# Router scores from un-normalised rows, constant products on TensorE ahead of two waits, and the convolution's first rows normalised tile by tile

## The edit

1. The items hT transpose x itself instead of the normalised rows, once x is updated, and are drained with one plain copy per half tile. The router weights are scaled beforehand by the norm's amplitude, in place, and the shift's share of the scores is one extra small product of column sums ("shift"). The score is then product times the row's reciprocal root plus that share.
2. The normalised rows are still made, since the gather takes them; they are written to memory later, after each softmax, the last tile's after affT.
3. TensorE runs 4 products of constants (128x512) ahead of the slot product, when the ranking is three rounds from its end and the items before are done, and 6 ahead of each mixture's first transposes. Their results are not used.
4. In the last pair of layer 0's mixture VectorE normalises each row tile for the convolution between the scatter's additions. The list of the convolution's head has the first product after one tile's rows, with the spectra ahead of it, and GpSimd's diagonals start one product later.

Declarations of the new buffers and semaphores are left out of this diff.

```diff
@@ -127,6 +127,8 @@
         o += [(kind, (t, 1), "V")]
+        if t == 1:
+            o += [("shift", (), "V")]
         if t:
@@ -158,9 +160,10 @@

-    o = turn(0) + turn(1) + [("spec", (i, h), "S") for i in range(2) for h in range(2)]
+    spec = [("spec", (i, h), "S") for i in range(2) for h in range(2)]
+    o = turn(0) + spec
     g, a = glu(0, 0)
-    o += [g, a] + turn(2) + [("row", (2, 0), "S"), ("row", (2, 1), "S")]
+    o += [g] + turn(1) + [a] + turn(2) + [("row", (2, 0), "S"), ("row", (2, 1), "S")]
     g, a = glu(0, 1)
@@ -638,6 +646,11 @@
                 return last
+
+            def keep_warm(count):
+
+                for _ in range(count):
+                    nc.tensor.matmul(PS[:, 7, :], ones[:, :], x[:, 0, 0:N], start=True, stop=True)

@@ -725,10 +738,16 @@
                     t, half = args
-                    m = NORM[("n2", int(l))] if kind == "hT" else NORM[("n1", 1)]
-                    pe.wait_ge(xn_ready, m + t + 1)
+                    if kind == "hT":
+                        pe.wait_ge(x_updated, 8 * l + 2 * t + 2)
+                    else:
+                        pe.wait_ge(xn_ready, NORM[("n1", 1)] + t + 1)
+                    rows = x if kind == "hT" else xn
                     for i in range(4):
-                        last = transpose(B[:, i * 128:(i + 1) * 128], xn[:, t, 4 * half + i::K8])
+                        last = transpose(B[:, i * 128:(i + 1) * 128], rows[:, t, 4 * half + i::K8])
+                elif kind == "shift":
+                    pe.wait_ge(shift_ready, 1 + l)
+                    last = nc.tensor.matmul(B[:, 0:EXPERTS], ones[:, :], shift_sums[:, :], start=True, stop=True)
                 elif kind == "logit":
@@ -740,6 +759,8 @@
                 elif kind == "slotT":
+                    pe.wait_ge(ranked, 1 + l)
+                    keep_warm(4)
                     pe.wait_ge(slots_ready, 1 + l)
@@ -1001,6 +1022,7 @@
             def mixture(l):
+                keep_warm(6)
                 turn_rows(l, 0, 0)
@@ -1025,6 +1047,10 @@
                 sc.activation(junk, source, ACT.Square, accum_out=ssq[:, m:m + 1]).then_inc(ssq_ready, 1)
+
+            def save_rows(l, t):
+                act_e.wait_ge(xn_ready, NORM[("n2", l)] + t + 1)
+                act_e.dma_start(xn_dram[l][t * 128:(t + 1) * 128, :], xn[:, t, :]).then_inc(xn_saved, 16)

@@ -1057,6 +1083,8 @@
                       .then_inc(aff_exp_done, 1)
+                    if t < T - 1:
+                        save_rows(l, t)
                     return
@@ -1102,14 +1130,16 @@
                     t, half = args
-                    norm = int(kind == "hT")
-                    if l:
+                    if kind == "hT":
+                        last = sc.activation(hT[:, 4 * half:4 * half + 4, t * 128:(t + 1) * 128],
+                                             B.rearrange("p (k n) -> p k n", k=4), ACT.Copy)
+                    else:
                         act_e.wait_ge(cols_ready, 1)
-                    for i in range(4):
-                        k = 4 * half + i
-                        last = sc.activation(hT[:, k, t * 128:(t + 1) * 128], B[:, i * 128:(i + 1) * 128],
-                                             ACT.Identity, bias=cols[:, l, 3 * norm, 0, k:k + 1],
-                                             scale=amp[:, l, norm, 0, k:k + 1])
+                        for i in range(4):
+                            k = 4 * half + i
+                            last = sc.activation(hT[:, k, t * 128:(t + 1) * 128], B[:, i * 128:(i + 1) * 128],
+                                                 ACT.Identity, bias=cols[:, 1, 0, 0, k:k + 1],
+                                                 scale=amp[:, 1, 0, 0, k:k + 1])
                 elif kind == "affT":
@@ -1123,10 +1153,8 @@
                 last.then_inc(drained_s, 1)
-                if kind == "hT" and args[1] == 1:
-                    t = args[0]
-                    act_e.wait_ge(xn_ready, NORM[("n2", l)] + t + 1)
-                    act_e.dma_start(xn_dram[l][t * 128:(t + 1) * 128, :], xn[:, t, :]).then_inc(xn_saved, 16)
+                if kind == "affT":
+                    save_rows(l, T - 1)
             act_e.wait_ge(cond_in, 32)
@@ -1288,6 +1316,15 @@

+            def fold_router(l):
+
+                r = router[:, l, :, :]
+                chain(v.tensor_tensor(shift_parts[:, :, :], r, cols[:, l, 3, 0, :].unsqueeze(2).to_broadcast([128, K8, EXPERTS]),
+                                      ALU.mult))
+                v.tensor_tensor(r, r, amp[:, l, 1, 0, :].unsqueeze(2).to_broadcast([128, K8, EXPERTS]), ALU.mult)
+                v.tensor_reduce(shift_sums[:, :], shift_parts[:, :, :].rearrange("p k e -> p e k"), AX.X, ALU.add)\
+                 .then_inc(shift_ready, 1)
+
             def choose(l):
@@ -1296,6 +1333,8 @@
                     chain(v.max(top, src))
+                    if r == rounds - 3:
+                        v.tensor_copy(ranked_mark[:, :], minus_half[:, :]).then_inc(ranked, 1)
                     rest = left[r % 2][0:EXPERTS, :]
@@ -1384,26 +1423,37 @@
                     return
-                elif kind in ("hT", "h1T"):
+                elif kind == "hT":
                     t, half = args
-                    norm = int(kind == "hT")
+                    last = v.tensor_copy(hT[:, 4 * half:4 * half + 4, t * 128:(t + 1) * 128],
+                                         B.rearrange("p (k n) -> p k n", k=4))
+                elif kind == "h1T":
+                    t, half = args
                     for i in range(4):
                         k = 4 * half + i
                         last = v.tensor_scalar(hT[:, k, t * 128:(t + 1) * 128], B[:, i * 128:(i + 1) * 128],
-                                               amp[:, l, norm, 0, k:k + 1], cols[:, l, 3 * norm, 0, k:k + 1],
+                                               amp[:, 1, 0, 0, k:k + 1], cols[:, 1, 0, 0, k:k + 1],
                                                ALU.mult, ALU.add)
+                elif kind == "shift":
+                    last = v.tensor_copy(shift_row[:, :], B[:, 0:EXPERTS])
                 elif kind == "logit":

                     t = args[0]
-                    chain(v.reduce_max(aff_cols[:, 0, t:t + 1], B[:, 0:EXPERTS], AX.X))
-                    v.tensor_scalar(shifted[:, t, :], B[:, 0:EXPERTS], aff_cols[:, 0, t:t + 1], None, ALU.subtract)\
+                    m = NORM[("n2", l)] + t
+                    dve.wait_ge(rstd_ready, m + 1)
+                    chain(v.scalar_tensor_tensor(shifted[:, t, :], B[:, 0:EXPERTS], rstd[:, m:m + 1], shift_row[:, :],
+                                                 ALU.mult, ALU.add))
+                    chain(v.reduce_max(aff_cols[:, 0, t:t + 1], shifted[:, t, :], AX.X))
+                    v.tensor_scalar(shifted[:, t, :], shifted[:, t, :], aff_cols[:, 0, t:t + 1], None, ALU.subtract)\
                      .then_inc(drained_v, 1)
-                    if t < T - 1:
-                        normalise(NORM[("n2", l)] + t + 1, xn[:, t + 1, :], x[:, t + 1, :])
+                    if t < T - 2:
+                        normalise(m + 1, xn[:, t + 1, :], x[:, t + 1, :])
                     dve.wait_ge(aff_exp_done, T * l + t + 1)
                     chain(v.reciprocal(aff_cols[:, 2, t:t + 1], aff_cols[:, 1, t:t + 1]))
                     v.tensor_scalar(aff[:, t, :], shifted[:, t, :], aff_cols[:, 2, t:t + 1], None, ALU.mult)\
                      .then_inc(aff_ready, 1)
+                    if t == T - 1:
+                        normalise(m, xn[:, t, :], x[:, t, :])
                     return
@@ -1415,6 +1465,8 @@
                     t, c = args
+                    if (t, c) == (1, 0):
+                        fold_router(1)
                     u = xn[:, t, c * N:(c + 1) * N]
@@ -1517,6 +1569,7 @@
             chain(amplitude(0, 1))
+            fold_router(0)
             for n in range(len(L0), IN_L1):
@@ -1528,11 +1581,20 @@

-            def scattered(g):
-                for i in range(2 * T):
+            def scattered(g, tiles=range(T)):
+                for i in range(2 * tiles[0], 2 * tiles[-1] + 2):
                     dve.wait_ge(scat_filled, g * 8 + i + 1)
                     part = x[:, i // 2, (i % 2) * N:(i % 2 + 1) * N]
                     v.tensor_tensor(part, part, PS[:, 6 + i % 2, :], ALU.add).then_inc(scat_added, 1)
+
+            def scattered_last(l):
+                for t in range(T):
+                    scattered(PAIRS * l + PAIRS - 1, [t])
+                    if l == 0 and t == 0:
+                        amplitude(1, 0)
+                        amplitude(1, 1).then_inc(cols_ready, 1)
+                    elif l == 0:
+                        normalise(NORM[("n1", 1)] + t - 1, xn[:, t - 1, :], x[:, t - 1, :])

@@ -1554,7 +1616,7 @@
                 if not more:
-                    scattered(g)
+                    scattered_last(l)

@@ -1566,11 +1628,8 @@
             mixture(0)
-            amplitude(1, 0)
```

(13 more changed lines are left out.)

## The program it belongs to

```python
h = modulate(rms_norm(x, norm1_g[l]), sh1, sc1)          # h * (1 + scale) + shift
if even: ... y = concatenate([pool, attn]) @ mix_w_out[i]
else:    y = conformer_conv(h, ...)   # (h @ w_pw1 + b) -> GLU -> conv -> layer norm, swish -> @ w_pw2 + b
x = x + g1 * y
h2 = modulate(rms_norm(x, norm2_g[l]), sh2, sc2)
x = x + g2 * expert_choice_moe(h2, router_w[l], exp_wg[l], exp_wu[l], exp_wd[l])

def expert_choice_moe(h, router_w, wg, wu, wd):
    cap = CAPACITY_FACTOR * n // N_EXPERTS                # 64 tokens for each of 16 experts
    aff = softmax((h @ router_w), axis=-1)
    gate, idx = top_k(aff.swapaxes(1, 2), cap)
    xs = h[idx]
    y = einsum('becf,efd->becd', silu(xs @ wg) * (xs @ wu), wd) * gate[..., None]
    return zeros.at[idx].add(y)
```

## Baseline

| | us |
|---|---|
| median of 3 runs | 1650.7 (1650.56 to 1653.14) |
| the profiled execution's own time | 1649.54 |
| its span | 1647.7 |
| PE busy | 1476.7 (90%) |
| DVE busy | 433.6 (26%) |
| ACT busy | 242.7 (15%) |
| mean granted TensorE clock | 0.958 |
| chain that ended last | PE 59%, DMA 34%, DVE 4% |

### One profiled run, no edit

The page is one execution under the profiler, slowest core; times in us unless marked ns, Lnnn a source line. Parts: engine busy times, 40 slices in busy tenths (PEclk is TensorE's granted clock), DMA queues, the critical chain, the costliest instruction groups (busy, mean ns, idle before and its releaser), DMA issues.

```text
span 1647.7 us, 15796 instructions
## 1 busy us (share of the span) xinstructions
PE 1476.7 (90%) x6157; PEld 619.8 (38%) x6157; DVE 433.6 (26%) x829; ACT 242.7 (15%) x495; POOL 76.4 (5%) x153
## 2 busy tenths in 40 slices
PE   4999999898699998998988999996699998988996
PEld 2654555544333322223323444443233323323322
DVE  1212545625111211212113232544212211112113
ACT  2223322212101000100001311121010100100001
POOL 1000000000000000000001300000000000000001
PEclk9997999998799999999999999997799999999998
DMA  9738545005999999999999401405599999999995
GB/s 329 283 107 308 195 156 199 5 26 208 404 418 421 421 422 421 421 422 421 422 421 399 178 1 51 153 26 241 219 421 421 420 422 421 422 422 422 421 421 207
DMA packets 93956, 499.31 MB, mean 303 GB/s; under 512 B 6936, under 2 KB 7983, under 8 KB 44366
## 3 DMA queue, kind: packets, MB, share of 16 engines
q1 hardware_dynamic: 90302, 485.43, 72.8%
q0 software_dynamic: 2304, 8.39, 1.3%
q10 hardware_dynamic: 1296, 4.72, 0.7%
HBM read 492.23 MB, written 6.29 MB: 303 GB/s over the span
## 4 chain that ended last, share of the span: by engine, by line
PE 59%; DMA 34%; DVE 4%; issue 2%; ACT 1%; SPq 0%; POOL 0%; POOLq 0%; DVEq 0%; ACTq 0%
PE PS L957 20%; DMA ring<-in_exp_wg_dram 16%; DMA ring<-in_exp_wu_dram 16%; PE PS L760 7%; PE PS L607 3%; PE PS L638 3%; PE PS L792 3%; PE PS L681 3%; PE PS L619 3%; PE PS L971 3%; PE PS L834 3%; PE PS L627 3%; PE PS L855 1%; PE PS L775 1%; DMA ring<-in_ada_w_dram 1%
## 5 line engine op out<-in xcount | busy, mean ns | idle before, releaser
L957 PE MATMUL PS<-ring,arena 128*64 128x512 f32 x3008 | 687.2, 605 | 54.5 <-DMA ring<-in_exp_wg_dram 21.1
L957 PEld LDWEIGHTS PS<-ring,arena 128*64 128x64 f32 x3008 | 216.7, 138 | 505.8 <-issue 387.6
L1535 DVE TENSOR_TENSOR x<-x,PS 128x512 f32<-128x512 f32 x128 | 88.0, 687 | 474.3 <-PE PS L971 474.3
L971 PE MATMUL PS<-arena 128*128 128x512 f32 x256 | 141.4, 641 | 3.2 <-DVE arena L1553 3.2
L760 PE MATMUL PS<-ring,hT 128*128 128x512 f32 x256 | 113.7, 600 | 0.0
L607 PE MATMUL PS<-consts,arena 128*128 128x128 f32 (+5 forms) x393 | 59.8, 297 | 36.7 <-DVE arena L1544 17.7
L1223 ACT ACTIVATE arena<-PS 128x512 f32<-128x512 f32 x32 | 17.4, 594 | 474.1 <-PE PS L957 474.1
L1553 DVE SCALAR_TENSOR_TENSOR arena<-PS,arena,g_row 128x512 f32<-128x512 f32 x32 | 22.6, 747 | 226.9 <-PE PS L957 226.9
L971 PEld LDWEIGHTS PS<-arena 128*128 128x128 f32 x256 | 38.2, 188 | 104.6 <-issue 96.7
L760 PEld LDWEIGHTS PS<-ring,hT 128*128 128x128 f32 x256 | 48.9, 192 | 61.3 <-issue 60.5
L607 PEld LDWEIGHTS PS<-consts,arena 128*128 128x128 f32 (+5 forms) x393 | 49.2, 168 | 54.1 <-issue 28.5
(11 more groups left out here) (152 smaller groups left out, 995.0 us busy)
## 6 DMA issues: line engine op xcount, KB each, us to landing
ring<-in_exp_wg_dram SPq DMA_DIRECT2D x64, 2048.0 KB, 22.8
ring<-in_exp_wd_dram SPq DMA_DIRECT2D x64, 2048.0 KB, 26.1
ring<-in_exp_wu_dram SPq DMA_DIRECT2D x60, 2048.0 KB, 26.0
ring<-in_ada_w_dram SPq DMA_DIRECT2D x24, 2048.0 KB, 10.0
ring<-in_conv_w_pw_dram SPq DMA_DIRECT2D x6, 2048.0 KB, 21.4
ring<-in_mix_w_out_dram SPq DMA_DIRECT2D x2, 2048.0 KB, 9.5
xn_rows<-xn ACTq DMA_DIRECT2D x8, 512.0 KB, 2.6
arena<-in_exp_wu_dram SPq DMA_DIRECT2D x2, 2048.0 KB, 19.9
```

Of the source, the lines that this page charges most:

```text
L957: last = nc.tensor.matmul(PS[64 * e:64 * e + 64, bank + half, :], lhs[:, k, 64 * e:64 * e + 64], w[:, e, kk, half * N:(half + 1) * N], sta ...
L971: nc.tensor.matmul(PS[:, 6 + i % 2, :], hot[:, (i // 2) * 128:(i // 2 + 1) * 128], y_rows[:, (i % 2) * N:(i % 2 + 1) * N], start=True, sto ...
L1535: v.tensor_tensor(part, part, PS[:, 6 + i % 2, :], ALU.add).then_inc(scat_added, 1)
```

## Forecast, written ahead of the run

Each mixture was taken as bound by weight transfers (399 to 422 GB/s). Layer 1's 6 to 7 us, layer 0's 2 to 3 and the convolution head's about 1 made 10 to 11 us: 1640 us, range 1635 to 1646.

## Timing with the edit

Run time stayed within half a per cent, down by 0.29%.

| | before | after |
|---|---|---|
| median, us | 1652.61 (7 runs, 1650.56 to 1653.31) | 1647.4 (7 runs, 1645.96 to 1650.2) |
| ratio, 95% interval | | 0.9971 (0.996 to 0.9983) |
| span of the profiled execution, us | 1647.7 | 1645.5 |
| mean granted TensorE clock | 0.958 | 0.961 |

The change is 0.3% faster: about 5 us by the medians, where 1640 had been forecast.

What follows compares the result with a forecast made beforehand.

Steps and rivals of the forecast that it cites:

- layer 0, 2 to 3 us won: Layer 0 up to its first mixture products: shorter road to scores, sooner gather and full clock, less four constant products; 2 to 3 us.
- The constant products were put at 3.4 us: Layer 0: the four constant products follow the conditioning products, which fill TensorE until 418.07, and add 3.4 us.
- The shortened road to the scores: Layer 0: two gate-row copies stay on ScalarE between the square and the last copy of transposed rows, so about 3 us go.
- The gather was to land sooner: Layer 0: the gather took 9.34 us against arriving weights; these end about 3 us earlier, so it should land sooner.
- The products were to begin at full clock: Layer 0: the first mixture products run at full clock; no separate size given.
- Layer 1, 6 to 7 us: Layer 1: raw-row scores save some 6 us less 0.3, constant products about 1.5 but 0 to 1.6 late; 6 to 7 us.
- the scores were to run at full clock: Layer 1: score products from raw rows take about 1.7 us at full clock, against 3.58 us at half clock.
- The head, about 1 us: Convolution head: last scatter about 1.5 us longer, but the first long product no longer waits for a second tile; about 1 us.
- Mixtures follow their first product nearly one for one: Both mixtures: what shortens the road to the first product shortens the whole, nearly one for one.
- the ring is full and idle while tokens are ranked: Each mixture: the weight ring is full during ranking, and its refill starts only when TensorE uses the first weights (DMA share 0.52).

## Afterwards

### Why the prediction was wrong

It forecast 1640 us, 10 to 11 us won, range 1635 to 1646; 1647.4 us was measured against 1652.6, so about 5 us won. The direction held, the size did not. The main cause of the measured outcome: without its constant products the change is worth about 12 us (1640.36 us measured), some 8 from the scores of raw rows (1644.48 us with these alone) and 4 from the convolution's new head; and the four constant products that TensorE runs ahead of layer 0's slot product take 4 to 6 us of it back. With those four alone taken out, the changed kernel took 1641.73 us, and added alone to the kernel before they made it 4.4 us slower (1657.04 us, ratio 1.0024).

- **The step that failed: layer 0, 2 to 3 us won.** From the last update of x to the end of the first 128 mixture products it was 6.0 us lost. The two priced terms, 3 us won on the road to the scores and 3.4 lost on the four, come to 0.4 us lost; the rest of the forecast gain, 2.4 to 3.4 us, stood on a sooner gather and a full clock, for which no size was given. Four terms:
  - The constant products were put at 3.4 us, their length at full clock. They took 5.95 us, uncovered. The granted clock had been 0.91 at 412 to 416 us and was 0.51 at 416 to 420, though TensorE was busy for 4.00 of 4.00 us there: after 0.82 us of idle time it had run the 32 selection products of 128x2 (3.52 us) ahead of them. The Trainium skill, "TensorE: Matmul & The Clock Gate", section "Part 1: The HAM clock gate", says that "the default state is throttled, and activity releases the throttle". This trace agrees in that the clock came back during the constant products (0.63, then 1.00); it also shows the lower level coming while the engine was busy. Not every such stretch does so: in the kernel before, the same 32 products behind a wait of about the same length ran at 1.00 to their end (the means there are 0.98 and 0.87, with idle time in them), and the clock fell only in the idle time behind them. With the four added to that kernel it fell 1 us into the four, and they took 5.33 us. So about 5 to 6 us were lost whether they began at the lower level or not.
  - The shortened road to the scores was put at 3 us. From the last update of x to the transpose of the affinities it went from 10.24 to 8.22 us, since the two gate-row copies (1.14 and 1.10 us) stand before the last plain copy on ScalarE. Then the two conditioning blocks, 4.95 and 5.31 us before, took 5.88 and 5.92 at a lower clock. Only 0.5 us of the 2.0 was left where the constant products begin (418.29 - 388.69 = 29.6 us against 418.07 - 387.99 = 30.1). With raw rows alone layer 0's whole stage took 74.0 us against 74.1. All five kernels scored from raw rows show 5.8 to 5.9 us, the three with the old scores 4.95 to 5.3. For the first block the traces show how: the clock came back to full 13.5 to 14.1 us after the update in all eight kernels, and a block that began 9.2 us after it instead of 11.3 stood longer at the lower level, 4.5 us against 2.8. Why the clock was low for longer under the second block was not isolated.
  - The gather was to land sooner because the weights would be through. It took 9.36 us after 9.34 before, and 9.23 to 9.64 in six further variants, begun anywhere from 418 to 425 us; in the changed kernel the DMA share was 1.01 at 420 to 424 us, just as it began with weights in flight.
  - The products were to begin at full clock. They took 29.94 us instead of 29.32, and began at a granted clock of 0.50 and 0.57: after the six constant products TensorE waited 4.8 us more for the rows, and the clock was down again. With the six but without the four they took 29.32 us, with neither 29.42: the six bought nothing there.
- **Layer 1, 6 to 7 us:** borne out by the traces, with one part open in the times. From the last update of x to the end of the first 128 mixture products it went from 69.3 to 62.3 us. The road to the end of the score products became 5.9 us shorter, as forecast, though the scores were to run at full clock and took 2.12 us here and 1.94 to 3.58 in the other kernels scored from raw rows, 3.58 being what they took before. The four constant products there kept the slot product about 0.8 us behind the ranking (VectorE's last step ended at 1160.48 us, the product ran at 1161.47; before, it ran 0.15 us behind that step), and the first 128 products gave back more, 27.70 us after 29.03. Four and six added to layer 1 of the kernel before won 3 us (1649.08 us against 1652.06); inside the changed kernel the medians show no such gain (1641.73 us with them and with layer 0's six, 1640.36 with no constant product at all).
- **The head, about 1 us:** right in kind, too small. The scatter was lengthened by 0.6 us (8.24 against 7.68), not 1.5, and the first long product came 3.0 us sooner. With the old head put back the kernel took 1651.32 us, 3.9 us more. The clock, which the forecast of this step left out, is part of it: the first 32 long matmuls took 15.4 to 16.7 us in the kernels with the old head, and with the new one 13.9 without layer 0's four and 15.6 with them. This gain made up for part of layer 0's loss; without it the total would have been further off.
- **Mixtures follow their first product nearly one for one:** held. In layer 0 it was 431.4 us from the end of the first 128 products to the last scatter before and 431.8 after, though the start had moved by 6.7 us. But the claim that the ring is full and idle while tokens are ranked is true of layer 1 only: in layer 0 of the kernel before the transfers ran at shares of 0.9 and more from 404 us to the refill; in the changed kernel they came near a stop (0.25) only once the products were late.

### What to carry to other kernels

In these kernels products of constants paid only where TensorE waited anyway and the real work followed at once. The same four cost 4 to 6 us in layer 0, behind conditioning work that filled the wait, and together with six more won 3 us in layer 1 of the kernel before, where TensorE waits; in the changed kernel the times did not show that gain. Check for each place where code is repeated (each layer) which engine ends last there, and price such products by the granted clock of the rows before them, not by their length elsewhere.

### What the runs showed of the hardware

The granted clock fell to its lower level (1.2 GHz) while TensorE was busy: 0.51 at 416 to 420 us of the changed kernel, during 32 products of 128x2 that had followed 0.82 us of idle time; four constant products of 128x512 then took 5.95 us where six in a row took 5.42 us right after, at 1.00. In the kernel before the same 32 products ran at 1.00 to their end at 418 us, and the lower level came in the idle time behind them. The gather of 128 rows took 4.25 to 4.38 us in layer 1, in the four kernels where it stands on the chain there, with nothing moving just ahead of it (0 GB/s at 1155 to 1162 us of the kernel before), and 9.23 to 9.64 us in layer 0 in all eight, with weight blocks in flight.
